# Moving the large GpSimd operations of a gated delta-rule block to VectorE and ScalarE, and re-ordering the steps around them

### Which function is being tuned?

```python
mod = c_act @ w_ada + b_ada                      # shifts, scales and gates
h = adaln(x, g_norm_mix, shift_m, scale_m)       # rms_norm(x) * (1 + scale) + shift
gate_b, gate_c, h_conv, q, k, v, z, a, bt = split(h @ w_in)
ya = rms_norm_groups(gate_b * conv3(gate_c * h_conv))
q, k, v = split(silu(conv4(concat(q, k, v))));   q, k = l2_normalize(q), l2_normalize(k)
# per chunk of the sequence, T = inverse of the unit lower triangular matrix
v_new = T @ (beta * v - beta * exp(g) * k @ state)
o     = q_dec @ state + attn @ v_new
state = state * exp(g_last) + k_dec.T @ v_new
yb = rms_norm(o) * silu(z)
x  = x + gate_m * (concat(ya, yb) @ w_out)
h  = adaln(x, g_norm_ffn, shift_f, scale_f)
x  = x + gate_f * ((silu(h @ w_gate) * (h @ w_up)) @ w_down)
out = adaln(x, g_norm_final, shift_o, scale_o)
```

### What was edited?

GpSimd keeps only operations on a few columns. Scaling of x by its norm (`norm_x`), the squares of k and q (`ksq`), and in blocks 0 to 7 the copy of T of chunks 1 and 3 move from VectorE to ScalarE. The gate fold, the scaling of the group norm (`gate_y`), the last shift (`final_x`), the clearing of T and the decay of the state move from GpSimd to VectorE; the decay becomes one operation a head with the sum that VectorE did before, four in place of one. The last part of the scalars and the lane solve are cut into shorter steps. All `conv_v` (Silu) steps stand ahead of `sumsq` (Ln), and in blocks 8 to 15 ahead of `scal0` (Exp, Ln) too. In blocks 0 to 7 the lane steps stand among the next block's k and v projection, the chunk steps of the body follow it, and the last ones go among the projection of the block after that. The scaling of o (`o_x`) follows its reduction some steps later.

```diff
-            out = [("scal0", b)]
+            out = [] if full(b) else [("scal0", b)]
...
-            v_ = [("conv_v", b, c) for c in range(NT)]
-            out += [("scal1", b), v_[0], ("sumsq", b), v_[1], k[0], ("scal2", b), v_[2], k[1], v_[3], k[2], k[3]]
+            out += [("conv_v", b, c) for c in range(NT)] + ([("scal0", b)] if full(b) else [])
+            gap = [("gap",)] * 2 if full(b) else []
+            out += [("sumsq", b), k[0]] + gap + [("scal1", b), k[1]] + gap + [("scal2", b), k[2], ("scal3", b, 0), k[3], ("scal3", b, 1)] + gap
...
-                    A = weave(proj_kv(b) + rest + prep, extra, casts, nxt_n + [("gap",)]) + weave(nxt_T, dec)
-                    A = weave(A, late) if late else A
+                    if late:
+                        lanes, body, end = late
+                        n = len(extra) // 4 * 2
+                        A = weave(proj_kv(b), extra[:n], casts[:3], weave(lanes, tail), nxt_n[:2])
+                        tail = end
+                        A += weave(weave(rest + prep, extra[n:], casts[3:], nxt_n[2:] + [("gap",)]) + weave(nxt_T, dec), body)
...
-                pool.tensor_tensor(out=stB[:, 2048 + (i % 2) * 512:2560 + (i % 2) * 512].bitcast(BF), in0=src,
-                                   in1=gates[:, 0 if i < 8 else 1, :], op=ALU.mult).then_inc(*fold_pool.tick(i))
+                if i < 8:
+                    op = dve.scalar_tensor_tensor(out=dst, in0=src, scalar=prm[:, c_gmix + i:c_gmix + i + 1], in1=gates[:, 0, :],
+                                                  op0=ALU.mult, op1=ALU.mult)
+                else:
+                    op = dve.tensor_tensor(out=dst, in0=src, in1=gates[:, 1, :], op=ALU.mult)
...
-                dve.tensor_scalar(out=xsb[:, tt, :], in0=src, scalar1=st[:, f, 4 + tt:5 + tt], scalar2=None, op0=ALU.mult
-                                  ).then_inc(*xs_dve.tick(b, f, tt))
+                act.activation(out=xsb[:, tt, :], in_=src, func=AF.Copy, scale=st[:, f, 4 + tt:5 + tt]
+                               ).then_inc(*xs_act.tick(b, f, tt))
...
-                dve.tensor_tensor(out=dst, in0=src, in1=src, op=ALU.mult).then_inc(*ksq_dve.tick(b, t, h))
+                act.activation(out=dst, in_=src, func=AF.Square).then_inc(*ksq_act.tick(b, t, h))
...
-                pool.tensor_tensor(out=Sd, in0=S32, in1=bc(col4(b, c, EGL_), P), op=ALU.mult).then_inc(*Sd_pool.tick(b, c))
...
-                dve.tensor_tensor(out=S32, in0=Sd, in1=ps3(("s", b, c)), op=ALU.add).then_inc(*S_dve.tick(b, c))
+                for h in range(4):
+                    op = dve.scalar_tensor_tensor(out=S32[:, h, :], in0=S32[:, h, :], scalar=col4(b, c, EGL_)[:, h:h + 1],
+                                                  in1=hs(psk(("s", b, c)), h), op0=ALU.mult, op1=ALU.add)
...
+                    if c % 2:
+                        act.wait_ge(*t_mm.at(b, c, lvl))
+                        act.activation(out=T[:, c, :], in_=psk(("t", b, c, lvl))[:], func=AF.Copy).then_inc(*T_act.tick(b, c, lvl))
...
-                pool.tensor_tensor(out=X[:, tt, :], in0=X[:, tt, :], in1=sh_o, op=ALU.add).then_inc(*fin_pool.tick(b, tt))
+                dve.tensor_tensor(out=X[:, tt, :], in0=X[:, tt, :], in1=sh_o, op=ALU.add).then_inc(*fin_dve.tick(b, tt))
```

More of the change, by code:

```diff
@@ L251, in emit @@
         ring_in = [ev("ring%d_in" % i) for i in range(NSLOT)]
[L252 to L255, removed]
+        setup_dve, setup_pool, setup_act, crep_dve, fold_dve, bc_mm, bc_dve = (
+            ev(n) for n in ("setup_dve", "setup_pool", "setup_act", "crep_dve", "fold_dve", "bc_mm", "bc_dve"))
+        ssx_act, rx_pool, xs_act, xT_mm, hT_act, hT_dve = (
+            ev(n) for n in ("ssx_act", "rx_pool", "xs_act", "xT_mm", "hT_act", "hT_dve"))
         pj_mm, pj_act, pj_dve, halo_pool = (ev(n) for n in ("pj_mm", "pj_act", "pj_dve", "halo_pool"))
-        ab_mm, ck_mm, ck_act, ksq_dve, ss_mm, cv_mm, v_act, kt_mm, kt_act = (
-            ev(n) for n in ("ab_mm", "ck_mm", "ck_act", "ksq_dve", "ss_mm", "cv_mm", "v_act", "kt_mm", "kt_act"))
+        ab_mm, ck_mm, ck_act, ksq_act, ss_mm, cv_mm, v_act, kt_mm, kt_act = (
+            ev(n) for n in ("ab_mm", "ck_mm", "ck_act", "ksq_act", "ss_mm", "cv_mm", "v_act", "kt_mm", "kt_act"))
         sca, scd, gc_mm, rows_mm, rows_dve = (ev(n) for n in ("sc_act", "sc_dve", "gc_mm", "rows_mm", "rows_dve"))
@@ L275, in emit @@
             ev(n) for n in ("fg_mm", "fu_mm", "fs_act", "fa_dve", "fd_mm", "x2_dve"))
-        fin_act, fr_pool, fin_dve, fin_pool = (ev(n) for n in ("fin_act", "fr_pool", "fin_dve", "fin_pool"))
+        fin_act, fr_pool, fin_dve = (ev(n) for n in ("fin_act", "fr_pool", "fin_dve"))
         def win_src(g):
@@ L351, in chunk_steps @@
             seq += [("st_p", b), ("st_v", b), ("st_s", b)] + ([("st_o", b)] if full(b) else [])
-            out = [("gap",)] * 5 + [("lane", b, i) for i in range(4)] + [("lane_out", b), ("gap",), ("gap",), ("lane_T", b)]
+            out = [("gap",)] * 5 + [("lane", b, i) for i in range(5)] + [("lane_out", b), ("gap",), ("gap",), ("lane_T", b)]
             out += [("gap",)] * (6 if full(b) else 4)
+            lanes, out = out, []
             for slot in range(len(seq) + skew * 3):
+                if slot == 13 and not full(b):
+                    body, out = out, []
                 for c in range(NT):
@@ L361, in chunk_steps @@
                         out.append(("gap",))
-            return out
+            return (lanes, out + [("gap",)] * 8) if full(b) else (lanes, body, out)
         def prep_steps(b):
-            out = [("scal0", b)]
+            out = [] if full(b) else [("scal0", b)]
             for t in ((1, 0) if full(b) else (1,)):
@@ L414, in ffn_steps, with norm_later @@
                 out += [("ffn_down", b, 1, 0, tt)] + ([("final", b, tt - 1)] if tt else []) + [("ffn_down", b, 1, 1, tt)]
-                out += ([("final_x", b, tt - 1)] if tt else []) + [("ffn_down", b, 1, 2, tt)]
+                out += [("ffn_down", b, 1, 2, tt)] + ([("final_x", b, tt - 1)] if tt else [])
             return out + [("final", b, 3)]
+        def norm_later(steps):
+            out, owed, n = [], None, 0
+            for s in steps:
+                takes = 2 if s[0] == "merge_t" else 1 if s[0] in ("merge_y", "st_p", "st_v", "st_s", "st_o", "norm_T") else 0
+                if owed and (n + takes > 2 or s[0] in ("st_o", "o_T")):
+                    out.append(owed)
+                    owed = None
+                out.append(s)
+                if owed:
+                    n += takes
+                    if s[0] in ("ffn_g", "ffn_u", "ffn_down", "proj"):
+                        dense += 1
+                        if dense == 2:
+                            out.append(owed)
+                            owed = None
+                if s[0] == "st_o":
+                    owed, n, dense = ("o_x",) + s[1:], 0, 0
+            return out + ([owed] if owed else [])
         def order():
@@ L422, in order @@
             yield from norm_steps(0, 0)[1]
-            late = []
+            late, tail = [], []
             for b in range(NB):
@@ L441, in order @@
                 if first:
-                    A = proj_kv(b) + weave(proj_rest(b), prep + dec)
-                    yield from weave(A, late)
-                    yield from weave(chunk_steps(b, 3), nxt_n + nxt_T + proj_kv(b + 1))
+                    lanes, body, end = late
+                    yield from weave(proj_kv(b), weave(lanes, tail))
+                    rest = proj_rest(b)
+                    yield from weave(weave(rest[:10], prep + dec), body + end)
+                    lanes, late = chunk_steps(b, 3)
+                    yield from weave(rest[10:], lanes)
+                    yield from norm_later(weave(late, nxt_n + nxt_T + proj_kv(b + 1)))
                     late = []
@@ L453, in order @@
                 yield from weave(rest[:2] + [n2[7]] + rest[2:-4] + n2T + rest[-4:], prep + dec)
-                yield from weave(ffn_steps(p), chunk_steps(b, 3), [("gap",)] * 2 + nxt_n + [("gap",)] + nxt_T + [("gap",)] * 4)
+                yield from norm_later(weave(ffn_steps(p), sum(chunk_steps(b, 3), []), [("gap",)] * 2 + nxt_n + [("gap",)] + nxt_T + [("gap",)] * 4))
                 late = [("final_x", p, 3)]
@@ L473, in col4, with T_ev @@
             return scx[set_of(b)][:, at + 4 * c:at + 4 * c + 4]
+        def T_ev(b, c, lvl):
+            return (T_act if c % 2 and not full(b) else T_dve).at(b, c, lvl)
         def hs(t, h):
@@ L673, in merge_t @@
                 if lvl < 6:
-                    t = take("n", ("t", b, c, lvl), T_dve.at(b, c, lvl))
+                    t = take("n", ("t", b, c, lvl), T_ev(b, c, lvl))
                     pe.wait_ge(*W_e)
@@ L927, in lane_T_ @@
                 sp.wait_ge(*lane_out.at(b))
-                sp.wait_ge(*(T0_pool.at(b - 1, 3) if b else T0_pool.at("all")))
+                sp.wait_ge(*(T0_dve.at(b - 1, 3) if b else setup_pool.at("T")))
                 for k in range(8):
@@ L993, in setup @@
```

(74 more changed lines are left out.)

117 lines of the change are left out of this document (41 added, 76 removed).

### What does the profiler show before the change?

The page is one execution under the profiler, slowest core; times in us unless marked ns, Lnnn a source line. Parts: engine busy times, 40 slices in busy tenths (PEclk is TensorE's granted clock), DMA queues, the critical chain, the costliest instruction groups (busy, mean ns, idle before and its releaser), DMA issues.

```text
span 2829.6 us, 49275 instructions; the slowest of 8 cores (2799.3 to 2829.6 us)
## 1 busy us (share of the span) xinstructions
PE 2420.8 (86%) x15809; PEld 1326.0 (47%) x16040; DVE 1336.8 (47%) x2659; ACT 928.2 (33%) x1513; POOL 568.0 (20%) x803
## 2 busy tenths in 40 slices
PE   4878777866695699998989989898998989999898
PEld 1444444444453454445545444454544444454443
DVE  2245665566555634534543453454345345434522
ACT  0423343344433252234225223422522441351221
POOL 3111442233302211211121021113102111210301
PEclk9778878877897899999999999999999999999999
DMA  7834457544531324363552536355253634524543
GB/s 188 194 105 110 128 146 188 128 125 106 157 113 43 105 77 150 112 186 95 171 167 85 152 106 192 103 162 164 83 151 118 202 102 156 169 80 136 159 132 127
DMA packets 361172, 380.30 MB, mean 134 GB/s; under 512 B 80944, under 2 KB 314672, under 8 KB 360928
## 3 DMA queue, kind: packets, MB, share of 16 engines
q1 hardware_dynamic: 350688, 355.78, 41.0%
q0 software_dynamic: 10240, 21.35, 5.3%
HBM read 364.35 MB, written 52.95 MB: 147 GB/s over the span
## 4 chain that ended last, share of the span: by engine, by line
PE 61%; DVE 11%; issue 8%; DMA 7%; ACT 5%; SPq 4%; POOL 3%; DVEq 1%; ACTq 0%; POOLq 0%; another core or an unknown queue 0%
PE ps L535 25%; PE ps L810 9%; PE ps L514 4%; DMA ring<-wout_bf 4%; PE ps L781 4%; PE ps L541 3%; PE ps L576 3%; SPq L930 2%; PE ps L524 1%; PE ps L667 1%; PE ps L685 1%; POOL st L981 1%; PE ps L587 1%; DMA arena<-lane_dr 1%; DVE arena L1467 1%
## 5 line engine op out<-in xcount | busy, mean ns | idle before, releaser
L535 PE MATMUL ps<-arena,ring 128*128 128x512 bf16 x2753 | 626.9, 379 | 16.9 <-ACT arena L1737 8.7
L535 PE MATMUL ps<-h1T,ring 128*128 128x512 bf16 (+1 forms) x1836 | 421.9, 383 | 19.8 <-DMA ring<-win_bf 8.5
L535 PEld LDWEIGHTS ps<-arena,ring 128*128 128x128 bf16 x2816 | 270.0, 98 | 321.0 <-issue 20.8
L810 PE MATMUL ps<-ring,arena 128*128 128x512 bf16 x1362 | 328.9, 392 | 2.7 <-issue 0.2
L535 PEld LDWEIGHTS ps<-h1T,ring 128*128 128x128 bf16 x1888 | 184.1, 102 | 224.3 <-issue 48.0
L1737 ACT ACTIVATE arena<-ps 128x512 f32<-128x512 f32 x176 | 104.3, 597 | 447.3 <-PE ps L535 444.4
L1539 DVE TENSOR_TENSOR arena<-ps,arena 128x512 bf16<-128x512 f32 x176 | 120.2, 689 | 259.5 <-PE ps L535 219.2
L810 PEld LDWEIGHTS ps<-ring,arena 128*128 128x128 bf16 x1408 | 137.2, 101 | 152.8 <-issue 19.3
L981 POOL TENSOR_TENSOR st<-st,prm 128x1 f32<-128x1 f32 (+2 forms) x192 | 157.5, 820 | 29.0 <-POOL st L1106 0.6
L1442 DVE TENSOR_TENSOR arena<-ps,cmb 128x512 bf16<-128x512 f32 x192 | 130.9, 684 | 51.3 <-PE ps L667 51.0
L1053 POOL TENSOR_SCALAR st<-st 128x1 f32<-128x1 f32 x96 | 22.6, 235 | 642.5 <-ACT xsb L1589 641.2
(11 more groups left out here) (207 smaller groups left out, 3730.1 us busy)
## 6 DMA issues: line engine op xcount, KB each, us to landing
ring<-wgu_bf SPq DMA_DIRECT2D x80, 1024.0 KB, 7.1
ring<-win_bf SPq DMA_DIRECT2D x59, 1024.0 KB, 7.3
ring<-wdn_bf SPq DMA_DIRECT2D x32, 1024.0 KB, 7.0
xin<-x_own SPq DMA_DIRECT2D x48, 512.0 KB, 5.2
ring<-w_ada SPq DMA_DIRECT2D x10, 2048.0 KB, 8.1
xin<-x_pre SPq DMA_DIRECT2D x32, 512.0 KB, 5.9
ring<-wout_bf SPq DMA_DIRECT2D x16, 1024.0 KB, 15.7
out<-arena SPq DMA_DIRECT2D x32, 512.0 KB, 3.1
```

What stands on the lines that cost most here:

```text
L535: mm = pe.matmul(t[:, 0:n], lhsT=wt[:, kc, j * P:(j + 1) * P], rhs=hT[:, kc, c0:TB], start=(kc == 0), stop=(kc == 7))
L810: mm = pe.matmul(psk(("fd", b, hf, tt))[:], lhsT=actT[:, J, tt * P:(tt + 1) * P], rhs=rtile(("d", b, hf, G))[:, j, :], start=(J == 0), sto ...
```

### How long did it take before?

| | before |
|---|---|
| median of 3 runs (lowest, highest) | 2911.03 us (2831.21, 2951.54) |
| profiled execution: its time, span of its slowest core | 2831.02 us, 2829.6 us |
| PE busy | 2420.8 us (86%) |
| DVE busy | 1336.8 us (47%) |
| ACT busy | 928.2 us (33%) |
| POOL busy | 568.0 us (20%) |
| mean granted TensorE clock of the slowest core | 0.918 |

### Faster or slower?

The kernel now needs 1.5% less time.

| | before | after |
|---|---|---|
| median of all runs (lowest, highest) | 2871.12 us (2827.63, 2951.54), 4 runs | 2789.88 us (2779.24, 3075.47), 4 runs |
| profiled execution: time, span of its slowest core | 2831.02, 2829.6 us | 2793.03, 2791.6 us |
| PE, DVE, ACT, POOL busy | 2420.8, 1336.8, 928.2, 568.0 us | 2411.9, 1323.2, 992.2, 278.2 us |

The ratio of after to before is 0.9849, 95% interval 0.9808 to 0.9889: 1.5% faster, which of 2831 us is 43 us (31 to 54). Both medians include executions in which a whole die ran at a lower clock; the ratio leaves them out, so it shows a smaller gain than the distance of the medians does.

What follows compares the result with a forecast made beforehand. TensorE was taken to bound the kernel, unevenly, with gains mostly before about 1100 us. Corners 30, queues and table loads 20, clock 18, less 15 for later costs, gave 53 us: 2831 to about 2778 us, range 2710 to 2855.

Steps and rivals of the forecast that it cites:

- The wait for the corners of the inverse: TensorE's 49.5 us wait for the inverse's corners: lane steps first and body later take back 30 us.
- Shorter queues and fewer table loads: Preceding blocks: shorter queues on VectorE and fewer table loads on ScalarE give some 20 us.
- hardly unloaded, as forecast: VectorE: not unloaded much; about 150 us leave it, some 44 and some 100 us come instead.
- 41 us of loads: ScalarE: loses up to 41 us of table loads, which stood in the chain of logarithms and exponentials.
- the 134 forecast: ScalarE's busy time: gains about 175 us of moved work and loses up to 41 us of table loads.
- The clock: 18 us: Preceding blocks: denser work raises the clock from 0.80 to 0.82 over about five stretches of 151 busy us, 18 us.
- The cost of 15 us in later blocks: 15 us taken off for the longer state update and for pushing VectorE work into the own blocks.
- GpSimd's 300 us "little waited for": GpSimd loses about 300 us of work, little of which is waited for.
- The strongest way to the other side, 2895 us: With the order worse placed than before, the kernel takes about 2895 us; slower by over 2% had chance 0.13.
- a late ScalarE and a longer state update: Scaling and squares queue behind exponentials waiting for TensorE; serial state update delays the next chunk 0.7 us 64 times.

### Why was the prediction right or wrong?

The direction and the place were right: faster, in the blocks of preceding tokens. The forecast was 53 us from the 2831 us of the profiled execution (1.9%); measured are 1.5%, 43 us, with an interval of 31 to 54. The measured 2789.9 us lie 12 us above the forecast, within its range. That the sum came out so near is in part luck: the corners gave 20 us less than forecast, the clock 8 more, and the later blocks took 4 less.

**The main cause.** The stage of the preceding tokens fell from 866 to 810 us, and two things made it. TensorE's busy time for the same matmuls fell from 639 to 613 us, and that comes from the order of the steps by way of the clock: with the new order and no operation moved to another engine it was already 611 us, at an unchanged idle time (230, before 227), and with everything changed but the old weave (the lane and chunk steps of a block spread evenly over the next one) it was 636. The clock stood at its lower level for 289 us before, 255 with the new order alone, 298 with the old weave, and 243 with the whole change. With the busy time at the lower level counted half, TensorE was busy 535, 534, 535 and 533 us in these four, so the clock accounts for the difference. TensorE's idle time fell from 227 to 197 us, and that comes from moving work from VectorE to ScalarE inside the new order: with the scaling of x, the squares and the odd copies moved to ScalarE it was 203, and the waits for VectorE in it fell from 135 to 83 us. In the old order moving work to other engines brought no idle time back (231 us), as the wait for the corners of the inverse grew from 45 to 68 us.

**The wait for the corners of the inverse: 30 of 49.5 us were to come back.** This is the step that failed. In this stage it fell from 45 to 35 us on average over the cores counted, so 10 us came back (on core 3 from 45.6 to 35.2), and over the whole span of the slowest core it stayed (49.5, 49.2): own blocks, where it had hardly stood (1 us), got 8 us of it on average. The new order with no operation moved brought back as little (45 to 34). Between the old and the new weave with all else changed it went from 64 to 35 us, yet all idle time together only from 210 to 197: waits for ScalarE grew by 12. So the new weave did cut this wait by 28 us, near the 30, but the rest of the change had lengthened it by 18 us first. Of the 36 us that the new weave was worth in this stage, 23 came through the clock and 13 through idle time.

**Shorter queues and fewer table loads: 20 us.** Idle time fell by 30 us in all, so some 20 beside the corners. The size was right. VectorE as a whole was hardly unloaded, as forecast (1337 to 1323 us), but in this stage it was (511 to 473 us on core 3), and the waits for it show the shorter queue (135 to 83 us with the work moved to ScalarE alone). The table loads are not shown as a gain of the whole. The silus put first alone, with 76 loads and 98 us of them gone, shortened this stage by 19 us, lengthened the own blocks by 35 and made the kernel 0.5% slower. I had counted 41 us of loads. That is also why ScalarE grew by 64 us and not by the 134 forecast.

**The clock: 18 us.** Measured are 26. The direction was right, the size too small, and the forecast took it from five stretches of 151 busy us, 755, where the stage has 639. The forecast also took it as a by-product of denser work; the new order alone cut busy time by 28 us with as much idle time as before, so where the idle time lies counts and not only how much there is.

**The cost of 15 us in later blocks.** Measured are 11 (own blocks 9, rest 2). With GpSimd's large operations moved to VectorE the own blocks took 16 us more than without. The new order by itself shortened them by 7, although the rows' transposes now wait 36 us for scalar steps that stand later. What the longer state update costs was not measured by itself.

**GpSimd's 300 us "little waited for".** Right: with GpSimd's large operations left where they were and all else changed, the kernel took 0.983 of before, the whole change 0.985; the intervals overlap.

**The strongest way to the other side, 2895 us.** It was real and the order is what avoided it: the exchange with the old order took 1.027 of before, 2927 us. VectorE then stood for GpSimd's roots for 114 us in own blocks, and when only the two scalings were put some steps behind their reductions, 35 of the 65 us lost there came back. The blame was put on a late ScalarE and a longer state update, which no run singled out.

### What carries over to other kernels?

Moving an operation to another engine also moves whoever stands behind it in that queue: here the same exchange made the kernel 2.7% slower in the old order and about 0.4% faster in the new one (0.985 against 0.989 of before, with intervals that overlap), so move and re-order together, and put an operation that needs another engine's small result some steps behind the request. In a stage where TensorE waits often, the order of the steps sets how much runs at the lower clock: with the same idle time it was worth 28 us of busy time. An engine's busy time that vanishes (98 us of table loads, 290 us of GpSimd) says nothing until a wait for it is found in the rows; and a wait that goes (28 us for ScalarE with the silus first) can come back behind another engine (23 us for VectorE).

### What did the runs show of the hardware?

TensorE's clock was worth nearly as much as all waits removed: 26 us of busy time for the same matmuls in one stage, between mean clocks of 0.833 and 0.850, beside 30 us of idle time. The 128x512 matmuls of this stage took 379 ns on average at the upper level and 625 to 629 at the lower, in each of the kernels. In two neighbouring slices of 6 us in which TensorE was busy 3.35 and 1.41 us the granted clock was 0.72 and 0.50. Some cores of four of the eight profiled executions show a third level, 0.81, for 63 to 225 us.

VectorE was slower in the stretches where GpSimd's large operations stand. On core 3 of the kernel before, the scaling of x (128x1024, float to bf16) took VectorE 1253 ns a piece in the stage of the preceding tokens and 744 in the own blocks, which is 18 us over its 36 pieces:

```profile
L1222 DVE TENSOR_SCALAR xsb<-xin,st 128x1024 bf16<-128x1024 f32 x36 | 45.0, 1253 | 0.0
...
L1222 DVE TENSOR_SCALAR xsb<-xin,st 128x1024 bf16<-128x1024 f32 x24 | 17.8, 744 | 0.0
```

One lane product with two SBUF inputs took 641 ns in that stage before and 529 after, where GpSimd's large operations are gone; in the own blocks it took 538 before. Another such product did not change (538, 536), and neither did operations that read PSUM (689 and 688 ns on the pages). The Trainium skill, "SBUF — State Buffer", section "SBUF: two separate sides", says that GpSimd and some VectorE operations share one pair of ports, among them those with two SBUF inputs; the first product agrees in direction, the second shows nothing of it. No run takes GpSimd's operations away and leaves the scaling of x on VectorE, so its cause is likely and not shown.
